# Both heads' a stacked in 64 columns: the Gram operands of a chunked delta-rule kernel

**Trace summary.** One profiled execution on the slowest core, in us unless ns is written; L12 is line 12 of the kernel. 1 busy time (PEld: TensorE's weight loads), 2 busy tenths in 40 slices (PEclk: granted clock), 3 DMA queues, 4 the chain that ended last, 5 costly groups with the idle time before them and its releaser, 6 DMA issues.

```text
span 4057.9 us, 57870 instructions
## 1 busy us (share of the span) xinstructions
PE 3857.8 (95%) x21178; PEld 3155.0 (78%) x21178; DVE 2287.2 (56%) x4547; ACT 1530.3 (38%) x3270; POOL 1846.3 (45%) x2272
## 2 busy tenths in 40 slices
PE   6999999999999999899999999999999999999998
PEld 5779877877778966677777997677777799778886
DVE  4256544677645643487564564446666456446666
ACT  3333334434443333333444333333334433334333
POOL 7351054666543122555555313345555531336664
PEclk9999999999999999999999999999999999999998
DMA  5320132354330021444333003122223300323332
GB/s 175 90 58 1 50 86 64 95 145 120 104 99 22 1 84 52 154 143 141 125 112 96 12 2 125 47 68 84 84 84 109 96 14 1 99 58 104 95 94 79
DMA packets 445737, 331.70 MB, mean 82 GB/s; under 512 B 18756, under 2 KB 404686, under 8 KB 442614
## 3 DMA queue, kind: packets, MB, share of 16 engines
q1 hardware_dynamic: 445454, 328.00, 26.4%
HBM read 306.43 MB, written 21.73 MB: 81 GB/s over the span
## 4 chain that ended last, share of the span: by engine, by line
PE 67%; DVE 13%; POOL 4%; issue 3%; ACT 3%; DMA 1%; SPq 1%; DVEq 0%; ACTq 0%; POOLq 0%
PE psum L740 66%; POOL wlo L650 4%; DVE xT L1809 2%; PE psum L744 2%; DMA wraw<-in_w_up 1%; DVE ffn_at L1812 1%; DVE xlo L1809 1%; ACT whi L1320 1%; DVE ws L1809 1%; DVE sev L2565 1%; DVE S L2039 1%; DVE kkn_y L1812 1%; DVE xT L1812 1%; DVE stage L1809 1%; DVE ops_ar L1812 1%
## 5 line engine op out<-in xcount | busy, mean ns | idle before, releaser
L650 POOL TENSOR_TENSOR wlo<-wraw,whi 128x256 fp32r<-128x256 f32 x1856 | 1624.7, 907 | 1681.0 <-ACT whi L1320 1680.3
L1320 ACT ACTIVATE whi<-wraw 128x1024 fp32r<-128x1024 f32 x472 | 499.4, 1058 | 1288.5 <-PE psum L740 1198.1
L740 PE MATMUL psum<-raw_hi,whi 128*128 128x512 f32 x1680 | 671.8, 400 | 31.4 <-POOL wlo L650 31.1
L740 PE MATMUL psum<-raw_lo,whi 128*128 128x512 f32 x1680 | 661.6, 394 | 0.0
L740 PE MATMUL psum<-raw_hi,wlo 128*128 128x512 f32 x1680 | 658.0, 392 | 0.0
L740 PE MATMUL psum<-xhi,whi 128*128 128x512 f32 x1344 | 549.8, 409 | 36.1 <-POOL wlo L650 25.5
L740 PE MATMUL psum<-xlo,whi 128*128 128x512 f32 x1344 | 531.6, 396 | 0.0
L740 PE MATMUL psum<-xhi,wlo 128*128 128x512 f32 x1344 | 530.6, 395 | 0.0
L1812 DVE SCALAR_TENSOR_TENSOR ffn_at<-ffn_at,fcw 128x512 f32<-128x512 f32 x320 | 361.4, 1129 | 199.0 <-ACT ffn_at L1320 193.3
L740 PEld LDWEIGHTS psum<-raw_hi,whi 128*128 128x128 f32 x1680 | 318.2, 189 | 121.4 <-POOL wlo L650 43.2
L1809 DVE TENSOR_TENSOR xT<-xT,psum 128x512 f32<-128x512 f32 x416 | 285.9, 687 | 212.6 <-PE psum L740 169.8
(11 more groups left out here) (357 smaller groups left out, 5474.9 us busy)
## 6 DMA issues: line engine op xcount, KB each, us to landing
wraw<-in_w_up SPq DMA_DIRECT2D x176, 512.0 KB, 3.8
wraw<-in_w_in SPq DMA_DIRECT2D x104, 512.0 KB, 3.9
wraw<-in_w_down SPq DMA_DIRECT2D x88, 512.0 KB, 3.5
wraw<-in_w_out SPq DMA_DIRECT2D x32, 512.0 KB, 4.1
wraw<-in_wq SPq DMA_DIRECT2D x32, 512.0 KB, 4.0
wraw<-in_wo SPq DMA_DIRECT2D x32, 512.0 KB, 3.9
kkn_y<-in_x_prompt SPq DMA_DIRECT2D x4, 2048.0 KB, 9.9
xT<-xT_scratch SPq DMA_DIRECT2D x4, 2048.0 KB, 8.2
```

What stands on the lines that cost most here:

```text
L650: ins = e.tensor_tensor(wlo[i][:, k, :], wraw[i][:, k, :], whi[i][:, k, :].bitcast(F32), ALU.subtract)
L740: return e.matmul(out, lhsT, rhs, start=start, stop=stop)
L1320: return e.activation(out, src, func, **k)
```

**Starting point.**

| | before |
|---|---|
| median of 3 runs | 4053.38 us (4052.83 to 4059.68) |
| span of the profiled execution | 4057.9 us |
| PE busy | 3857.8 us (95%) |
| DVE busy | 2287.2 us (56%) |
| ACT busy | 1530.3 us (38%) |
| POOL busy | 1846.3 us (45%) |
| chain that ended last | PE 67%, DVE 13%, POOL 4%, issue 3%, ACT 3% |

**Task.**

```python
def step(S, inp):
    r_t, d_t, k_t, v_t, a_t, b_t = inp
    Sa = jnp.einsum('bhvk,bhk->bhv', S, a_t)
    S = S * d_t[:, :, None, :] + Sa[..., :, None] * b_t[..., None, :] + v_t[..., :, None] * k_t[..., None, :]
    return S, jnp.einsum('bhvk,bhk->bhv', S, r_t)
...
S, y = wkv_scan(S0, r_h, d_h, k_h, v_h, -kk, kk * a_h)
```

**Patch.**

`ops_ar` holds 128 columns for a head pair: a stacked for both heads in columns 0 to 63, r in 64 to 127. The two Gram products move 128 columns instead of 192. VectorE writes a with one instruction over 128 partitions instead of two over 64. The mask becomes two instructions for a head pair: one reads the 64 columns of a twice and spreads them to both heads, one masks the r part. ScalarE copies a into the block-diagonal `ops_a`, four instructions for a pair of chunks, behind the copies to `TM`; the product with the state waits for them. `sw` shares memory with the second `ops_ar`.

```diff
--- before.py
+++ after.py
@@ -132,7 +132,12 @@
         ops_k0 = sb("ops_k0", [P, NP, P])
         shifted = sb("shifted", [P, 2, TB + 1])
         ops_v0 = sb("ops_v0", [P, NP, P])
-        ops_ar = [sb(f"ops_ar{i}", [P, NP, 192]) for i in range(2)]
+        ops_a = [sb(f"ops_a{i}", [P, NP, P]) for i in range(2)]
+        ops_ar0 = sb("ops_ar0", [P, NP, P])
+        ar1_at = nc.sbuf_base
+        sw = sb("sw", [P, 12, 4, B])
+        sb("ar1_rest", [P, NP * P - 12 * 4 * B])
+        ops_ar = [ops_ar0, nc.alloc_sbuf_tensor_at("ops_ar1", [P, NP, P], F32, offset=ar1_at)]
         gC = [sb(f"gC{i}", [P, NP]) for i in range(2)]
         ws = sb("ws", [P, NP * (384 + 512 + 256 + 128)])
         dec = sb("dec", [P, NP, C + 1])
@@ -151,7 +156,6 @@
         sffn = sb("sffn", [P, 2 * NF, 2 * B])
         sp = sb("sp", [P, NIN, 2 * B])
         sz = sb("sz", [P, NRW, B])
-        sw = sb("sw", [P, 12, 4, B])
         shn = sb("shn", [P, KT, B + 1])
         sq_s = sb("sq_s", [P, KT, B])
         fin = sb("fin", [P, 176])
@@ -272,6 +276,7 @@
         dec_freeV, dec_freeG = sem("dec_freeV"), sem("dec_freeG")
         pool_ops, vec_ops = sem("pool_ops"), sems("vec_ops", 2)
         ops_freeG = sem("ops_freeG")
+        ops_a_ready = sem("ops_a_ready")
 
         wk_mm, wk_act, wk_vec = sems("wk_mm", 8), sems("wk_act", 8), sems("wk_vec", 8)
         qt_free, pool_qt = sem("qt_free"), sem("pool_qt")
@@ -593,7 +598,7 @@
             e.sem_inc(consts, 1)
             for t, v in ((ones_bd, 0.0), (S, 0.0), (carry, 0.0), (ccarry, 0.0),
                          (fcarry, 0.0), (Zs[0], 0.0), (gram_mask, 1.0), (ident64, 0.0),
-                         (scan_mask, 1.0), (sh_pad, 0.0), *((t, 0.0) for t in (ops_b0, ops_k0, ops_v0, *ops_ar))):
+                         (scan_mask, 1.0), (sh_pad, 0.0), *((t, 0.0) for t in (ops_b0, ops_k0, ops_v0, *ops_a))):
                 e.memset(t[:], v).then_inc(gch, 1)
                 e.wait_ge(gch, c(gch))
             e.memset(scan_mask[:, :].rearrange("p (c t) -> p c t", c=NC)[:, :, 0:1], 0.0).then_inc(gch, 1)
@@ -898,8 +903,8 @@
                             e.wait_ge(free[bk], c(free[bk]))
                         elif i:
                             e.wait_ge(wk_vec[bk], c(wk_vec[bk]))
-                        mm(psum[:, bk, 0:192], ops_b[i][:, p, :], ops_ar[i][:, p, :])
-                        mm(psum[:, bk, 192:384], ops_k[i][:, p, :], ops_ar[i][:, p, :]).then_inc(wk_mm[bk], 1)
+                        mm(psum[:, bk, 0:P], ops_b[i][:, p, :], ops_ar[i][:, p, :])
+                        mm(psum[:, bk, P:2 * P], ops_k[i][:, p, :], ops_ar[i][:, p, :]).then_inc(wk_mm[bk], 1)
                 for i, p in both:
                     bk = bank(i, p)
                     e.wait_ge(wk_vec[bk], c(wk_vec[bk]))
@@ -924,12 +929,13 @@
                             ins = mm(psum[:, bk, 64:128], Zs[i][:, p, :], half(QT[i][:, p, 1, :], m, 0))
                         ins.then_inc(wk_mm[bk], 1)
                 for i in range(2):
+                    e.wait_ge(ops_a_ready, c(ops_a_ready))
                     for p in range(NP):
                         bk = bank(i, p)
                         e.wait_ge(wk_vec[bk], c(wk_vec[bk]))
                         if i:
                             e.wait_ge(wk_vec[bank(0, p)], c(wk_vec[bank(0, p)]))
-                        mm(psum[:, bk, 0:P], ops_ar[i][:, p, 0:P], S[:, p, :], True, False)
+                        mm(psum[:, bk, 0:P], ops_a[i][:, p, :], S[:, p, :], True, False)
                         mm(psum[:, bk, 0:P], GM[i][:, p, 1, 0:P], TM[i][:, p, 256:384], False, True).then_inc(wk_mm[bk], 1)
                     for p in range(NP):
                         bk = bank(i, p)
@@ -941,7 +947,7 @@
                         y, s = psum[:, bk, 0:C], psum[:, bk, P:2 * P]
                         mm(s, TM[i][:, p, 0:P], Us[i][:, p, :], True, False)
                         mm(s, TM[i][:, p, P:2 * P], TM[i][:, p, 256:384], False, True)
-                        mm(y, S[:, p, :], ops_ar[i][:, p, P:192], True, False)
+                        mm(y, S[:, p, :], ops_ar[i][:, p, C:2 * C], True, False)
                         mm(y, Us[i][:, p, :], GM[i][:, p, 0, P:192], False, False)
                         mm(y, TM[i][:, p, 256:384], GM[i][:, p, 1, P:192], False, True).then_inc(wk_mm[bk], 1)
                         c.skip(wk_act[bk], 1)
@@ -1408,6 +1414,12 @@
                 for i, p, bk in both:
                     e.wait_ge(wk_mm[bk], c(wk_mm[bk], 2))
                     act(TM[i][:, p, :], psum[:, bk, :]).then_inc(wk_act[bk], 1)
+                for i in range(2):
+                    e.wait_ge(vec_ops[i], c(vec_ops[i]))
+                    for h in range(2):
+                        a = slice(64 * h, 64 * h + 64)
+                        ins = act(ops_a[i][a, :, a], ops_ar[i][a, :, 0:C])
+                    ins.then_inc(ops_a_ready, 1)
                 if more is not None:
                     dec_chunk(more)
                 for l in range(1, len(MERGES)):
@@ -1982,10 +1994,8 @@
             def operands(i, t0):
 
                 e.wait_ge(dec_readyV, c(dec_readyV))
-                tt(ops_ar[i][:, :, P:192], Z[:, 0:4, bass.ds(t0, C)], dec[:, :, 1:C + 1])
-                for h in range(2):
-                    a = slice(64 * h, 64 * h + 64)
-                    stt(ops_ar[i][a, :, a], kkn[a, :, bass.ds(t0, C)], -1.0, dec[a, :, 0:C])
+                tt(ops_ar[i][:, :, C:2 * C], Z[:, 0:4, bass.ds(t0, C)], dec[:, :, 1:C + 1])
+                stt(ops_ar[i][:, :, 0:C], kkn[:, :, bass.ds(t0, C)], -1.0, dec[:, :, 0:C])
                 e.tensor_copy(gC[i][:, :], dec[:, :, C]).then_inc(vch, 1)
                 e.wait_ge(vch, c(vch))
                 e.sem_inc(vec_ops[i], 1)
@@ -2002,8 +2012,12 @@
 
                 for i, p, bk in both:
                     e.wait_ge(wk_mm[bk], c(wk_mm[bk]))
-                    tt(GM[i][:, p, :, :], psum[:, bk, 0:384].rearrange("p (a c) -> p a c", a=2),
-                           gram_mask[:, :].unsqueeze(1).broadcast_to([P, 2, 192])).then_inc(vch, 1)
+                    gram = psum[:, bk, 0:2 * P].rearrange("p (a c) -> p a c", a=2)
+                    tt(GM[i][:, p, :, 0:P].rearrange("p a (h t) -> p a h t", h=2),
+                       gram[:, :, 0:C].unsqueeze(2).broadcast_to([P, 2, 2, C]),
+                       gram_mask[:, 0:P].rearrange("p (h t) -> p h t", h=2).unsqueeze(1).broadcast_to([P, 2, 2, C]))
+                    tt(GM[i][:, p, :, P:192], gram[:, :, C:2 * C],
+                       gram_mask[:, P:192].unsqueeze(1).broadcast_to([P, 2, C])).then_inc(vch, 1)
                     e.wait_ge(vch, c(vch))
                     e.sem_inc(wk_vec[bk], 1)
                 for i, p, bk in both:
```

**Outcome.** New time over old: 1.0414, so slower.

The changed kernel takes 4276.38 us (median of 4 runs, 4192.68 to 4315.64) against 4055.45 us (4052.83 to 4059.68): ratio 1.0414, 95% interval 1.0341 to 1.0486. The profiled execution took 4254.47 us with a span of 4252.8 us, 194.9 us more than the span before. Runs of this kernel differ among themselves far more than those of the kernel before, and the two slowest of the four are left out of the ratio; the ratio of the two medians is 1.054.

What follows compares the result with a forecast made beforehand. Where the change acts, VectorE's chain of waits was taken as the bound, not TensorE. Minus 10 (operands), plus 8 (masks), plus 3 (ScalarE's copies) gave about plus 1 to 2 us: 4055 us predicted, between 4042 and 4069.

Steps and rivals of the forecast that it cites:

- the narrower Gram products: In a block's second pair the last Gram product ends long before VectorE's last mask, so a third fewer columns saves nothing.
- A block's first pair: Its operands are made beforehand, so only it gains from fewer Gram columns, about as much as ScalarE's copies give back.
- Operands, 0.84 us less for a pair: On VectorE, one write of a fewer per chunk, 0.42 us each; over 12 pairs about 10 us less.
- the faster end: If splitting the mask is nearly free and the copies hide, the 10 us stay saved: near 4043 us; faster by over 0.2%: 0.22.
- Masks, 0.04 to 0.12 us more each: On VectorE, two instructions replace one for each mask; over 12 pairs 4 to 12 us more, likeliest 8.
- ScalarE's copies, 0.31 us each: Four copies ahead of the first merge copy, priced by the spacing of two decay activations: 1.24 us more on ScalarE.
- about 0.4 us of a delay remains: TensorE gets the first merge copy late in 8 of 16 pairs, those with decays that follow operands: 3 us more.

**Why the prediction was wrong.**

The main cause of the slowdown is TensorE's clock. ScalarE's four copies, put ahead of the merge rounds, make TensorE wait 0.61 to 0.76 us there in three pairs of each block, and behind nine of these twelve waits the granted clock fell from 1.00 to 0.50 for 44 to 48 us. The nine pairs in which it fell took 196 us more than their counterparts in which it did not; the profiled span grew by 194.9 us. With the same copies moved behind the third merge round, and TensorE's and VectorE's programs as in the change, the kernel took 4043.46 us and no pair fell; with such copies alone, of a constant, added to the kernel before, it took 4380.11 us and 14 of 16 pairs fell.

- **That the narrower Gram products lie off the path of three pairs in four: right.** They are not what brings the clock down either: moving 192 columns again, with the rest of the change kept, left the kernel at 4327.59 us. A block's first pair could gain from them, the prediction said; with the copies moved late it took 48.06 us instead of 48.90, though the runs do not part what the Gram products gave of this from what the operands gave.
- **Operands, 0.84 us less for a pair: right in kind, a little small.** One write of a replaced two, and from the write of r to the copy of gC VectorE took 0.68 us instead of 1.21, so 1.06 less for the two chunks of a pair. Less about 0.56 us for eight slower masks that leaves 0.50, and with the copies moved late a second pair took 50.23 us against 50.70. In all the change was then worth 0.2 to 0.4%. The prediction named this as the faster end, near 4043 us, "if splitting the mask is nearly free and the copies hide". The copies do not hide where the change puts them.
- **Masks, 0.04 to 0.12 us more each: right.** 0.77 instead of 0.70 us.
- **ScalarE's copies, 0.31 us each: too small.** They took 0.43 us each from start to start (1.72 us for four). They are half as tall as the decays they were priced by, and as long, 0.41 us, so the lesser height saved nothing. But the decays start 0.33 us apart, each before the one ahead of it has ended; of the copies, which change between partitions 0 to 63 and 64 to 127, each started after the one ahead had ended. TensorE's wait was 0.61 to 0.76 us in 12 pairs, instead of 0.4 us in 8. The Trainium skill, "VectorE: DVE Perf Modes", section "The TRN2 errata — SBUF-src ops pay a fixed extra latency per instruction", gives 224 cycles and one for each element at 1.2 GHz for such a copy (without the divisor that its formula has for faster modes), an estimate of 0.40 us; the trace agrees (median 0.413 us).
- **The step that failed: that "about 0.4 us of a delay remains" costs 0.4 us, in 8 pairs, 3 us in all.** The prediction priced a wait of TensorE by its own length, and took the clock of 1.00 for given. Even the right length, 0.75 us in 12 pairs, would have been 9 us; the pairs that kept their clock show that the sum was otherwise sound, 0.2 us less to 0.5 us more for a pair. What it left out is that behind such a wait TensorE goes on at half clock long after the wait is over: 21 to 23 us more for each pair that falls.

The runs also grade the wait, by one profiled execution of each kernel. None ahead of the merge products (the kernel before, and the change with its copies moved behind the third merge round): 0 falls in 32 pairs. A wait of 0.11 to 0.15 us: 3 falls in 16 pairs of the change with ScalarE's two decay activations moved behind the first merge round (one of the 16 had no wait), 0 in 4 in the change and 0 in 4 in the change with 192-column Gram products, 2 in 4 with the copies of a, and 2 in 4 with copies of a constant, added alone to the kernel before. Waits of 0.61 us and more: 9 in 12 in the change, 12 in 12 in the change with 192-column Gram products, with the copies of a alone, and with copies of a constant alone. The Trainium skill, "TensorE: Matmul & The Clock Gate", section "A second HAM failure mode: psum-queue depth-cycling", tells of a kernel whose short idle moments between groups of matmuls came often enough to make the clock swing between its two levels; these runs agree in that short idle moments went ahead of the falls, one of 0.11 to 1.57 us at the start of the merge rounds ahead of each.

Left open: by what the chip's clock falls at such a wait; why block 4 of the change kept its clock in the profiled execution with waits of 0.76 us, where with 192-column Gram products all 12 such waits were followed by a fall; and why a wait at the Gram products, about 0.8 us in a pair with the copies moved late, brings no fall, where one of 0.14 us ahead of the merge products sometimes does. What differs in the rows is what TensorE does behind it, 128-column products and transposes there, 64-column products here. This was not tried apart.

**What to carry to other kernels.**

A short wait of the busiest engine can cost almost thirty times its length (here some 22 us behind 0.75 us); here it stood ahead of a phase of 64-column products. So look at the granted clock pair by pair before and after, not only at the sum of busy times. Work given to an idle engine should go to a place in its program where nobody is about to need it: with the same four ScalarE copies ahead of the first merge round the changed kernel was over 4% slower than before, with them behind the third 0.3% faster. Where runs of a changed kernel scatter far more than those of the kernel before, look for something that happens in some repetitions of the work and not in others, and count it.

**What was not expected of the hardware.**

- The granted clock fell behind waits as short as 0.11 us and came back only 44 to 48 us later, although TensorE was busy all through the stretch. In each of the 52 such stretches that five kernels show it came back when the 64-column merge products were over, 1.9 to 5.3 us after the first of the 128-column products with the state (in the first pair of the change these start at 342.24 us, and the clock is back at 346).
- Of two kernels with equal programs on TensorE and VectorE, whose ScalarE program differs in the place of two activations of 0.62 us together, one took 4276.38 us and the other 4144.05 us.
- A ScalarE copy of 64 partitions by 256 elements took 0.41 us, as long as the decay activation of 128 by 260 (0.42 us). Four such copies, in turn from partition 0 and from partition 64, followed each other at 0.43 us, where the decays, both from partition 0, follow at 0.33 us. VectorE shows the like before the change: the half-height write of a from partition 0 starts 0.34 us after the write of r, which starts there too, and the one from partition 64 another 0.42 us later. That the change of partition is what keeps them apart was not tried.
